# Down stage of a feed-forward block: first four output tiles share one pass over the activations, and two more seven-product pairs in each gate-up stage

### What is the reference?

```python
D_FF = 2816                                   # 22 tiles of 128

def swiglu(x, w_gu, w_down):
    gate, up = jnp.split(x @ w_gu, 2, axis=-1)
    return (jax.nn.silu(gate) * up) @ w_down

def hybrid_layer(h, ...):
    h = h + 0.5 * rmsnorm_2(swiglu(rmsnorm_2(h, norm_g[0]), ffn1_gu, ffn1_down), norm_g[1])
    ...
    h = h + 0.5 * rmsnorm_2(swiglu(rmsnorm_2(h, norm_g[4]), ffn2_gu, ffn2_down), norm_g[5])
    ...
```

### What does the change do?

The pairs 20 and 21 become seven-product pairs too. The down stage takes its first four output tiles together: for each activation tile k, eight matmuls with the high part of the activation (four tiles, high and low weights) and then four with its low part; tiles 4 to 7 follow one by one as before. The weight blocks of the first four tiles are laid out in that order, and the banks of the down stage's tiles are others. The high parts of activation tiles 0 to 3 go into a slot of the weight sums, and are rounded while pair 21 is on TensorE; all others are rounded after the last pair, with casts of weight units between them. VectorE makes the low parts 0 to 3 in the last turn of its loop, after the merges and scalings of pair 21, and the others after the loop.

```diff
-RINGS = {"down": (6, 7, 0, 1, 2, 3, 6, 7), ...
+RINGS = {"down": (4, 5, 6, 7, 0, 1, 6, 7), ...
-SUM_PAIRS = tuple(range(4, 20))
+SUM_PAIRS = tuple(range(4, 22))
 ACT_OVER_SUMS = 16
+ACT_OVER_WEIGHTS = 4
...
-        def hi_of(k):
+        def hi_of(gu, k):
+            if k < ACT_OVER_WEIGHTS:
+                slot = (first_block[gu] // UNIT + 2 * FT - SLOTS) % SLOTS
+                over = (w_sums_hi, w_sums_lo)[k // 2][:, slot]
+                return over.rearrange("p (k a) f -> p k (a f)", k=2)[:, k % 2]
             return act_hi[0][:, k] if k < ACT_OVER_SUMS else act_hi[1][:, k - ACT_OVER_SUMS]
...
             def tile_ready(stage, m, k):
-                used = (first_block[stage] + (m + 1) * k) // UNIT
+                used = (first_block[stage] + (max(m + 1, LEADS) if stage[0] == "down" else m + 1) * k) // UNIT
...
ScalarE, loop over the pairs j
                             if j == FT - 1:
-                                act_highs(range(12, 16))
+                                act.wait_ge(*after("product", ("unit", own + 2 - SLOTS)))
+                                act_highs(range(ACT_OVER_WEIGHTS))
...
-                            if j == FT - 3:
-                                act_highs(range(4))
-                            elif j == FT - 2:
-                                act_highs(range(4, 12))
-                            elif j < 2:
+                            if j < 2:
                                 x_sum_highs((2 * j, 2 * j + 1))
                         high_parts(units_to(q) + 2 * FT + SLOTS)
-                        act_highs(range(16, FT))
+                        for n in range(3):
+                            act_highs(range(4 + 6 * n, 10 + 6 * n))
+                            high_parts(units_to(q) + 2 * FT + SLOTS + n + 1)
...
VectorE, loop over the pairs j
-                            elif j == FT - 2:
-                                act_lows(range(8))
                             elif j == FT - 1:
-                                act_lows(range(8, 16))
+                                act_lows(range(ACT_OVER_WEIGHTS))
...
-                        act_lows(range(16, FT))
+                        act_lows(range(ACT_OVER_WEIGHTS, FT))
...
TensorE, product()
-                leads = LEADS if leading else 1
+                leads = LEADS if leading or stage[0] == "down" else 1
...
-                        split = leading and m < leads
+                        split = 1 < leads and m < leads
...
lay_out_second()
-            weights.append(blocks_of(i[f"ffn{s + 1}_down_2"][l]))
+            weights.append(leads_first(blocks_of(i[f"ffn{s + 1}_down_2"][l]), LEADS, FT))
```

More of the change, by code:

```diff
@@ L41 @@
 OUT1_LEADS = 2
-RINGS = {"down": (6, 7, 0, 1, 2, 3, 6, 7), "out2": (0, 1, 2, 3, 0, 1, 6, 7), "gate": (0, 1, 2, 3, 6, 7, 0, 1),
+RINGS = {"down": (4, 5, 6, 7, 0, 1, 6, 7), "out2": (0, 1, 2, 3, 0, 1, 6, 7), "gate": (0, 1, 2, 3, 6, 7, 0, 1),
          "proj": (2, 3, 6, 7, 0, 1, 6, 7)}
@@ L1150, in act_highs @@
                                 act.wait_ge(*after("act_formed", (q, k)))
-                                act.activation(hi_of(k), act_raw[:, k], ACT.Copy).then_inc(*done("act_high", (q, k)))
+                                act.activation(hi_of(gu, k), act_raw[:, k], ACT.Copy).then_inc(*done("act_high", (q, k)))
                         for j in range(FT):
@@ L2006, in act_lows @@
                                 v.wait_ge(*after("act_high", (q, k)))
-                                v.tensor_tensor(act_lo[:, k], act_raw[:, k], hi_of(k).bitcast(F32), ALU.subtract)\
+                                v.tensor_tensor(act_lo[:, k], act_raw[:, k], hi_of(gu, k).bitcast(F32), ALU.subtract)\
                                     .then_inc(*done("act_low", (q, k)))
@@ L2148, in product @@
                         continue
-                    x_h, x_l = (hi_of(k) if stage[0] == "down" else hi[:, k]), lo[:, k]
+                    x_h, x_l = (hi_of(("gu", *stage[1:]), k) if stage[0] == "down" else hi[:, k]), lo[:, k]
                     if leading and k == 0 and ms[0] == 0:
@@ L2191, in product @@
                         mm = pe.matmul(acc[acc_of[t]][:], whi[:, u % SLOTS, i], x_l, start=False, stop=(k == k_tiles - 1),
-                                       skip_group_check=leading and m < leads)
+                                       skip_group_check=1 < leads and m < leads)
                         keys = [("unit", u)] if i == UNIT - 1 else []
```

### What does the profiler show before the change?

One profiled execution on the slowest core, in us unless ns is written; L12 is line 12 of the kernel. 1 busy time (PEld: TensorE's weight loads), 2 busy tenths in 40 slices (PEclk: granted clock), 3 DMA queues, 4 the chain that ended last, 5 costly groups with the idle time before them and its releaser, 6 DMA issues.

```text
span 2585.9 us, 38831 instructions
## 1 busy us (share of the span) xinstructions
PE 2530.0 (98%) x14668; PEld 2142.4 (83%) x14668; DVE 1624.6 (63%) x2277; ACT 1129.6 (44%) x1710; POOL 1547.3 (60%) x1760
## 2 busy tenths in 40 slices
PE   7999999999999999999999999999999999999997
PEld 3888777678998877778998877999887777999886
DVE  7888667537995058738995047898128656897125
ACT  6323323536444244446444246445234466445234
POOL 1334377557996544237996545998544315998543
PEclk9999999999999999999999999999999999999999
DMA  7212111222323222112323222333222102333222
GB/s 302 71 58 98 52 45 42 82 98 82 112 102 106 90 96 69 39 66 83 110 102 106 90 102 78 107 107 106 98 90 80 66 28 80 107 108 105 98 98 74
DMA packets 63850, 234.68 MB, mean 91 GB/s; under 512 B 7360, under 2 KB 8000, under 8 KB 63168
## 3 DMA queue, kind: packets, MB, share of 16 engines
q1 hardware_dynamic: 61616, 223.06, 25.1%
q10 hardware_dynamic: 2064, 9.26, 1.0%
HBM read 230.00 MB, written 2.10 MB: 90 GB/s over the span
## 4 chain that ended last, share of the span: by engine, by line
PE 90%; DVE 5%; issue 1%; ACT 1%; POOL 1%; DMA 0%; ACTq 0%; SPq 0%; DVEq 0%; POOLq 0%
PE banks L2191 15%; PE banks L2181 14%; PE banks L2182 14%; PE banks L2212 8%; PE banks L2210 8%; PE banks L2211 8%; PE banks L2613 2%; PE banks L2619 2%; PE banks L2614 2%; PE banks L2309 1%; POOL wlo L495 1%; PE banks L2399 1%; DVE banks L1272 1%; PE banks L2733 1%; PE banks L2682 1%
## 5 line engine op out<-in xcount | busy, mean ns | idle before, releaser
L495 POOL TENSOR_TENSOR wlo<-raw,whi 128x256 fp32r<-128x256 f32 x1072 | 843.8, 820 | 958.8 <-ACT whi L610 958.3
L610 ACT ACTIVATE whi<-raw 128x1024 fp32r<-128x1024 f32 (+1 forms) x396 | 388.7, 984 | 340.4 <-PE banks L2191 187.4
L2181 PE MATMUL banks<-xhi,whi 128*128 128x512 f32 x896 | 354.4, 395 | 2.6 <-DVE z L2072 2.6
L2182 PE MATMUL banks<-xhi,wlo 128*128 128x512 f32 x896 | 349.1, 390 | 0.0
L2191 PE MATMUL banks<-xlo,whi 128*128 128x512 f32 x928 | 335.2, 395 | 2.2 <-DVE xlo L1280 2.2
L1244 DVE TENSOR_TENSOR sq_sum<-sq_sum,tmp 128x512 f32<-128x512 f32 x52 | 37.4, 719 | 428.4 <-ACT tmp L642 428.4
L2191 PE MATMUL banks<-act_lo,whi 128*128 128x512 f32 x704 | 273.9, 389 | 0.0
L1994 DVE TENSOR_TENSOR w_sums_lo<-w_sums,w_sums_hi 128x1024 fp32r<-128x1024 f32 x128 | 199.1, 1555 | 65.2 <-ACT w_sums_hi L621 65.2
L2210 PE MATMUL banks<-x_sums_hi,w_sums_hi 128*128 128x256 f32 x768 | 217.4, 283 | 0.0
L2212 PE MATMUL banks<-x_sums_lo,w_sums_hi 128*128 128x256 f32 x768 | 217.3, 283 | 0.0
L2211 PE MATMUL banks<-x_sums_hi,w_sums_lo 128*128 128x256 f32 x768 | 217.3, 283 | 0.0
(11 more groups left out here) (498 smaller groups left out, 6393.3 us busy)
## 6 DMA issues: line engine op xcount, KB each, us to landing
raw<-in_stream SPq DMA_DIRECT2D x396, 512.0 KB, 3.2
ada_raw<-in_stream SPq DMA_DIRECT2D x24, 512.0 KB, 7.1
h<-in_x ACTq DMA_DIRECT2D x2, 2048.0 KB, 9.1
out<-h SPq DMA_DIRECT2D x4, 512.0 KB, 2.6
ctx_raw<-in_ctx ACTq DMA_DIRECT2D x1, 1024.0 KB, 13.3
dft_t<-in_dft_t ACTq DMA_DIRECT2D x1, 1024.0 KB, 4.8
ple_raw<-in_ple ACTq DMA_DIRECT2D x2, 512.0 KB, 3.2
mixpar<-in_mixpar ACTq DMA_DIRECT2D x2, 384.0 KB, 3.4
```

The costliest lines, as they stand in the source:

```text
L495: piece = pool.tensor_tensor(wlo[:, i, s], raw[:, i, s], whi[:, i, s].bitcast(F32), ALU.subtract)
L610: act.activation(whi[:, u % SLOTS, used], raw[:, u % SLOTS, used], ACT.Copy)\
L2181: pe.matmul(acc[acc_of[t]][:], whi[:, u % SLOTS, i], x_h, start=(k == 0), stop=False, skip_group_check=split)
L2182: pe.matmul(acc[acc_of[t]][:], wlo[:, u % SLOTS, i], x_h, start=False, stop=False, skip_group_check=split)
```

### How fast was the old version?

| | |
|---|---|
| time, median of 3 runs | 2588.76 us (2586.07 to 2589.52) |
| profiled execution | 2587.75 us, span 2585.9 us |
| granted TensorE clock, mean | 0.997 |
| PE (TensorE matmuls) | 2530.0 us busy, 98% |
| DVE (VectorE) | 1624.6 us, 63% |
| ACT (ScalarE) | 1129.6 us, 44% |
| POOL (GpSimd) | 1547.3 us, 60% |
| longest entry in the list of PE's waits | 14.6 us in 5 waits, on the first block's weights |

### What did the forecast say?

The prediction took TensorE, busy in 98% of the span, to bound the kernel where the change acts. Its terms summed as 2588.8 - 6.6 (cheaper pairs) + 11.2 (new waits) = 2593.4 us, range 2589.0 to 2597.0 us.

### Faster or slower?

New time over old: 1.004, so close to no change.

The changed kernel takes 2599.04 us (median of 7 runs, 2595.22 to 2603.24) against 2588.26 us before (7 runs, 2586.07 to 2589.52): ratio 1.004, 95% interval 1.0029 to 1.0051, so 10.8 us slower. The profiled execution has 2599.04 us, a span of 2597.3 us and a mean granted clock of 0.993, where it was 0.997 before.

The account below looks back on a forecast made before the run.

Parts of the forecast that it names:

- The gain of the pairs: Two cheaper pairs in each of four stages: eight pairs at 0.83 us (10.08 against 10.91 us) save 6.6 us.
- The down stage's order: In the down stage the number of matmuls doesn't change, only their order; activations after the first cost nothing.
- The wait: At each down stage start TensorE stands about 2.8 us for low part 0 (789.6 to 792.4), four times: 11.2 us.
- The sum: Whole kernel: 2588.8 - 6.6 + 11.2 = 2593.4 us, slower by 0.18%.
- the edge of 0.2%: Whole kernel: limit between the outcomes within 0.2% (chance 0.49) and slower (0.42); the forecast of 0.18% slower lay close.

### Why was the prediction right and wrong?

The main cause of the slower time is the order of VectorE's work in its turn for the last pair. Low part 0 of the activations comes behind six merges and scalings that wait for the pair's last matmul, so TensorE stands still for 2.8 us at each of the four starts of the down stage, and then runs at half clock for some microseconds. With nothing changed but those low parts put ahead of the merges, the kernel took 2582.74 us, 16.3 us less than the changed kernel's 2599.04 us and less than the 2588.14 us of before.

- **The gain of the pairs: right.** Predicted were 6.6 us from 10.08 us against 10.91 us per pair. The new pairs take 10.08 and 10.07 us. Of two kernels without the wait, the one with the new pairs took 2582.74 us and the one with the pairs 20 and 21 plain 2588.35 us, 5.6 us apart; the 95% interval of the first against before, 3.4 to 8.8 us, holds both 5.6 and 6.6.
- **The down stage's order costs nothing by itself: right.** With four tiles together but the last two pairs plain, the kernel took 2588.35 us, ratio 0.9999 to before.
- **The wait: right.** Predicted were 2.8 us four times, 11.2 us; TensorE's list of waits has 11.2 us in 4 waits, the longest 2.8 us. Counted as the prediction counted it, from the time at which the next matmul would have started (808.24 + 0.23 us) to the time at which it did (811.43 us), the first wait was 2.96 us, so the step is right to within 0.2 us. Its price without the half clock is 10.3 us: with idle matmuls in front of the wait, which kept the clock at 1.00, the kernel took 2593.01 us, and without the wait 2582.74 us.
- **The sum: this step failed.** The prediction put the wait down as the whole price of standing still: "It stands for about 2.8 us, four times: 11.2 us", and priced every matmul behind it at 0.227 us. It left out a term: behind each wait the granted clock fell from 1.00 to 0.50, and matmuls started 0.43 us apart until it rose again. With the idle matmuls, which left low part 0 as late as it was (4.84 against 4.81 us behind the end of the last pair), TensorE stood for 1.11 us in place of 2.81 us, the clock stayed at 1.00 and the kernel took 2593.01 us, close to the predicted 2593.4 us. The missing term is thus 2599.04 - 2593.01 = 6.0 us, or 8.0 us by the distances between the matmuls in the one trace of the changed kernel, whose mean granted clock, 0.993, was the lowest of its runs. It took the time out of the range, which ended at 2597.0 us, and from about the edge of 0.2% to 0.4%.

The kernel before gave a hint: two idle matmuls stand ahead of other stages' starts in the program (`keep_busy`). The Trainium skill's page "TensorE: Matmul & The Clock Gate", section "What's actually happening", says that half clock is the default state and that activity releases the throttle. The traces here agree: granted clock 1.00 under steady matmuls, 0.50 behind each of the four waits, and 1.00 again under matmuls some microseconds later.

### What carries over to other kernels?

When a stage's start comes to hang on a chain of another engine, look at that engine's program order: work whose inputs are already there should stand ahead of the work that waits for the last result. Price a new wait of TensorE as the wait and what the clock loses behind it, which here was about half as much again (6.0 us on 11.2 us), and read the pace of the matmuls from their starts and the granted clock, since busy time showed the engine at half speed as fully busy (2.00 us of 2.00 us, with 6 matmuls in place of 10). If the wait can't be removed, matmuls that are thrown away can keep the clock up: here they brought back 6.0 us of 10.8 us.

### What did the runs show of the hardware?

In the changed kernel TensorE had run without a gap before each of the four waits of 2.8 us (before the first it was busy for 26.00 us of the 26.00 us from 780 to 806 us), and the granted clock fell from 1.00 to 0.50 behind all four. It came back after different times: the 16 matmuls behind them, 3.63 us at full clock, took 5.19 to 6.54 us. With two idle matmuls (1.88 us) in front, TensorE stood for 1.11 us at the same four places, and the granted clock fell behind none.

One low part, the same instruction on the same shape, took VectorE about 0.68 us or 1.22 us. These are windows of the kernel with the low parts put ahead of the merges, and then of the changed kernel, in stretches where VectorE mostly made low parts (stretch, length, busy us and instructions of PE, PEld, DVE, ACT and POOL, which is GpSimd, granted clock, DMA share, GB/s):

```profile
808.00:810.40 2.40, 2.40 (x21) 2.36 (x20) 2.29 (x2) 1.74 (x5) 2.40 (x4) 1.00 0.02 7
```

```profile
813.70:816.20 2.50, 2.50 (x8) 1.92 (x7) 2.50 (x6) 0.00 (x0) 0.00 (x0) 0.57 0.06 21
```

In the first, GpSimd was busy throughout (2.40 of 2.40 us), and two low parts took 2.40 us by the timeline; in the second it did nothing (0.00), and six, from 813.71 us on, took 3.69 us. ScalarE and TensorE's clock differ between the two windows as well, but don't explain it: with the idle matmuls in front of the wait, two low parts from 812.76 us on took 1.28 us while ScalarE rounded activations (811.28 to 814.50 us), the granted clock was 1.00 and GpSimd did nothing. The Trainium skill's "GPSIMD Engine Reference", section "Specifications", says that the two engines share SBUF interfaces, with contention for VectorE instructions that have two SBUF inputs, and a low part has two. The traces agree (2.40 us for two beside a busy GpSimd, 1.28 us beside an idle one), though no run here took GpSimd's work away to test it alone.
